# VectorE's order inside a chunk of the mLSTM heads of a two-layer hybrid decoder

## The edit

In the loop over the chunks VectorE's calls are reordered. The state update `dve_C` goes to the front, `dve_vw` ahead of `dve_columns` (the denominators), and `dve_k` ahead of `dve_hmt`. No call is added or dropped, and the other engines' programs keep their order.

```diff
         for c in range(NCH):
             c0, n, t, lo, s = chunk(c)
+            if c > 0:
+                dve_C(l, c - 1)
             dve_mask(l, c)
+            dve_vw(l, c)
             if c > 0:
                 dve_columns(l, c - 1)
-                dve_C(l, c - 1)
-            dve_vw(l, c)
+            if t < NTL - 1:
+                for h in next_heads(t, s):
+                    dve_k(l, t + 1, h)
             if c > 0:
                 dve_hmt(l, c - 1)
             if t < NTL - 1:
-                for h in next_heads(t, s):
-                    dve_k(l, t + 1, h)
                 if s == 1:
                     dve_gate_sums(l, t + 1)
                 if s == 2:
```

## What the kernel has to compute

```python
def mlstm_chunk(q, k, v, ig, logf, C0, n0, m0):
    ...
    s = jnp.einsum('bhtd,bhsd->bhts', q, k) * w_intra
    num = jnp.einsum('bhts,bhse->bhte', s, v) + w_inter[..., None] * jnp.einsum('bhed,bhtd->bhte', C0, q)
    den = jnp.sum(s, axis=-1) + w_inter * jnp.einsum('bhd,bhtd->bht', n0, q)
    h = num / jnp.maximum(jnp.abs(den), jnp.exp(-m))[..., None]
    ...
    C = decay[..., None, None] * C0 + jnp.einsum('bhs,bhse,bhsd->bhed', w_state, v, k)
    n = decay[..., None] * n0 + jnp.einsum('bhs,bhsd->bhd', w_state, k)
    return h, (C, n, m_last)
# in mixer:
    h = h * lax.rsqrt(jnp.mean(h * h, axis=-1, keepdims=True) + EPS) * W['g_mlstm_out'][l]...
    h_m = (jax.nn.sigmoid(o)... * h).reshape(B, T, D_MLSTM)
```

## Where the time went without the edit

| what | value |
|---|---|
| time, median of 3 runs | 2852.15 us (2851.72 to 2852.48) |
| the profiled execution's own time | 2851.62 us |
| its span, slowest core | 2850.5 us |
| spans of the 8 cores | 2847.2 to 2850.5 us |
| mean granted TensorE clock of the cores | 0.956 to 0.960 |
| TensorE matmul busy | 2621.4 us (92%) |
| VectorE busy | 1386.3 us (49%) |
| ScalarE busy | 815.0 us (29%) |
| GpSimd busy | 331.9 us (12%) |
| chain that ended last | PE 82%, DVE 7%, ACT 5%, issue 4% |

### Its profile

The page is one execution under the profiler, slowest core; times in us unless marked ns, Lnnn a source line. Parts: engine busy times, 40 slices in busy tenths (PEclk is TensorE's granted clock), DMA queues, the critical chain, the costliest instruction groups (busy, mean ns, idle before and its releaser), DMA issues.

```text
span 2850.5 us, 41049 instructions; the slowest of 8 cores (2847.2 to 2850.5 us)
## 1 busy us (share of the span) xinstructions
PE 2621.4 (92%) x14608; PEld 1247.1 (44%) x14608; DVE 1386.3 (49%) x2439; ACT 815.0 (29%) x1390; POOL 331.9 (12%) x498
## 2 busy tenths in 40 slices
PE   6899999865998999999999999998659989999997
PEld 2444444422444444444444444443235544444443
DVE  2333255675666354442444144466756655443426
ACT  3301115654444211111220101255545431101013
POOL 0000001242223000000000000022332210000000
PEclk9999999986999999999999999999779989999998
DMA  7422030023003533231212132100310144131203
GB/s 175 75 46 45 16 54 1 1 45 55 1 1 52 96 67 76 59 60 23 45 23 45 23 60 38 17 1 4 61 32 1 31 75 78 53 72 47 45 1 123
DMA packets 36614, 129.76 MB, mean 46 GB/s; under 512 B 8512, under 2 KB 8896, under 8 KB 28736
## 3 DMA queue, kind: packets, MB, share of 16 engines
q0 software_dynamic: 16640, 90.86, 19.1%
q1 hardware_dynamic: 19776, 36.27, 4.1%
HBM read 199.99 MB, written 17.98 MB: 76 GB/s over the span
## 4 chain that ended last, share of the span: by engine, by line
PE 82%; DVE 7%; ACT 5%; issue 4%; POOL 1%; DMA 0%; DVEq 0%; ACTq 0%; SPq 0%; POOLq 0%
PE ps L569 20%; PE ps L574 19%; PE ps L595 19%; PE ps L943 4%; PE ps L733 4%; PE ps L615 3%; PE ps L620 3%; PE ps L761 3%; PE ps L638 2%; PE ps L499 2%; DVE xn L1365 2%; DVE l_xc L1802 1%; DVE l_xc L1831 1%; PE ps L899 1%; PE ps L904 1%
## 5 line engine op out<-in xcount | busy, mean ns | idle before, releaser
L569 PE MATMUL ps<-xn,r 128*128 128x512 bf16 (+1 forms) x3040 | 615.1, 346 | 9.9 <-DVE xn L1365 7.4
L1388 DVE TENSOR_TENSOR f_h<-f_sg,ps 128x512 bf16<-128x512 f32 (+1 forms) x380 | 226.7, 597 | 794.8 <-PE ps L574 733.4
L574 PE MATMUL ps<-xn,r 128*128 128x512 bf16 (+1 forms) x3040 | 610.2, 344 | 0.0
L1031 ACT ACTIVATE f_sg<-ps 128x512 f32<-128x512 f32 (+1 forms) x380 | 199.1, 525 | 1267.2 <-PE ps L569 1149.5
L595 PE MATMUL ps<-f_h,f_r 128*128 128x512 bf16 (+1 forms) x3040 | 551.0, 344 | 1.1 <-DVE x L1410 0.9
L1410 DVE SCALAR_TENSOR_TENSOR x<-ps,x 128x512 f32<-128x512 f32 (+1 forms) x560 | 328.2, 599 | 212.1 <-PE ps L595 203.2
L569 PEld LDWEIGHTS ps<-xn,r 128*128 128x128 bf16 x3040 | 262.9, 99 | 300.3 <-issue 24.6
L574 PEld LDWEIGHTS ps<-xn,r 128*128 128x128 bf16 x3040 | 265.1, 98 | 288.8 <-issue 3.3
L595 PEld LDWEIGHTS ps<-f_h,f_r 128*128 128x128 bf16 x3040 | 261.0, 98 | 288.7 <-issue 1.7
L733 PE MATMUL ps<-xn,r 128*128 128x512 bf16 (+1 forms) x640 | 139.4, 376 | 38.6 <-ACT t_h L1292 9.9
L1365 DVE SCALAR_TENSOR_TENSOR xn<-x,vec,rs 128x512 bf16<-128x512 f32 (+1 forms) x240 | 156.8, 711 | 36.1 <-ACT rs L1003 36.1
(11 more groups left out here) (203 smaller groups left out, 2354.9 us busy)
## 6 DMA issues: line engine op xcount, KB each, us to landing
r<-wgu POOLq DMA_DIRECT2D x44, 1024.0 KB, 15.7
f_r<-wdn POOLq DMA_DIRECT2D x44, 512.0 KB, 10.1
r<-win POOLq DMA_DIRECT2D x8, 1024.0 KB, 13.3
s_F<-sCT SPq DMA_DIRECT2D x16, 512.0 KB, 5.1
oCT<-s_F SPq DMA_DIRECT2D x16, 512.0 KB, 2.8
yT<-x SPq DMA_DIRECT2D x4, 2048.0 KB, 8.8
x<-xT SPq DMA_DIRECT2D x3, 2048.0 KB, 13.4
r<-wlr POOLq DMA_DIRECT2D x4, 1024.0 KB, 13.2
```

What stands on the lines that cost most here:

```text
L569: i = pe.e.matmul(pg[:, 0:n], lhsT=wt[:, kc, jj * 128:(jj + 1) * 128], rhs=xn[:, kc, c0:c0 + n], start=(kc == 0), stop=(kc == NKC - 1))
L574: i = pe.e.matmul(pu[:, 0:n], lhsT=wt[:, kc, 256 + jj * 128:256 + (jj + 1) * 128], rhs=xn[:, kc, c0:c0 + n], start=(kc == 0), stop=(kc == ...
L1031: act.e.activation(out=sg[u % 2][:, 0:n], in_=ps[(b0 + 2 * u) % 7][:, 0:n], func=AF.Silu).then_inc(act.done, act.tick("sg", l, f, g, u))
L1388: dve.e.tensor_tensor(out=hg[:, jl, c0:c0 + n], in0=sg[u % 2][:, 0:n], in1=ps[(b0 + 2 * u + 1) % 7][:, 0:n], op=ALU.mult).then_inc(dve.don ...
```

## Timing with the edit

The edit cost 2.5% of the run time.

| | before | with the change |
|---|---|---|
| first measurement, median | 2852.23 us | 2922.08 and 2925.57 us: ratio 1.0248, 95% interval 1.0216 to 1.0281 |
| measured again later (experiment 5), median | 2851.9 us | 2868.1 us: ratio 1.0059, interval 1.0044 to 1.0073 |
| span of a core at full clock, median | 2849 us | 2865 us |
| the profiled execution of the first measurement: time, span | 2851.62, 2850.5 us | 2922.08, 2921.0 us |
| TensorE busy in it | 2621.4 us | 2674.7 us |

What follows compares the result with a forecast made beforehand. The prediction took TensorE's fixed order to set the end in the heads, with VectorE mattering where TensorE waits. Its terms, 27 - 9 + 3 = 21 us slower, gave 2873 us, range 2863 to 2882 us.

Steps and rivals of the forecast that it cites:

- The terms for the change itself: Heads stage, both layers: 27 us lost to the copy of `k`, 9 regained, 3 lost elsewhere, 21 us in sum.
- The numerator starts 1.6 us late in chunks 1, 2, 3, 4, 8 and 12: Heads, chunks without output projection: TensorE's numerator waits for `hn` behind the copy of `k`, starting 1.6 us late.
- Each such chunk loses 2.2 us, as the transposes wait on for the gated output: Same six chunks in each of two layers: transposes of `hmt` start 2.2 us late, 27 us in all.
- the 27: Heads of both layers: total delay in us from 12 chunks losing 2.2 us each.
- The value product ahead wins 9 us: Heads, two layers: waits for `vw` absorb delay in chunks 2 and 3 and halve in chunk 15, about 9 us.
- 3 us for later denominators and the late chunk 11: Heads: VectorE late in chunk 11, and later denominators hold ScalarE's reads and a bank of `k`; 3 us, estimated.

Runs made afterwards that it cites:

- experiment 5: The changed kernel as it is, measured again later on one chip against the kernel before: 2868.1 us, ratio 1.0059 (1.0044 to 1.0073).

## Review

### Why the prediction was wrong in the size and right in the direction

Between the kernel before and the first measurement of the changed one the slowest core became 71 us longer. Of these, 57 us came from stretches in which TensorE was granted 0.81 of its clock on some pairs of cores, and about 15 us from the change itself.

The main cause of what belongs to the change: TensorE's numerator of a chunk waits for the head output `hn` of the chunk behind, and the change puts `hn` behind VectorE's copy of `k`, which TensorE makes as its last product before the numerator. With that one move alone a core took 2869.9 us instead of 2849.3, with the move undone in the changed kernel 2845.4. With the whole change a core at full clock takes 2865 us and the kernel 2868.1 us, 0.59% (0.44 to 0.73) over the kernel before.

The first measurement, against which the forecast of 2873 us (2863 to 2882) stands, was 2922 us and up, a ratio of 1.0248. The step that failed is the silent one that TensorE would be granted the same clock in both kernels. In that measurement pairs of cores went at a granted clock of 0.81 for about 160 us, once or twice, and the pair with two such stretches ended at 2921 us where cores without one ended at 2864. That is 57 of the 71 us between the spans of the slowest cores. Measured again, the changed kernel showed no such stretch in the executions compared, and a delay of 14 us put into the kernel before by other means brought none either. So neither the order nor the lateness is enough to bring them. What started them in that measurement stays open. That it was the chip's condition at the time is a reading, and it was only argued: against it stands that in the first comparison all four executions of the changed kernel had such pairs, by the spans and clocks of their cores, and none of the four of the kernel before had one; for it, that none of the 34 executions compared later, of the changed kernel and of the five kernels tried beside it on two chips, had one.

The Trainium skill, page "TensorE: Matmul & The Clock Gate", section "Seeing it yourself", describes a peak-current limiter that takes a whole die to 13/16 of the clock once three of its cores run dense matmuls, and holds it while the load lasts. The level agrees with the 0.81 here. The rest does not: the kernel before runs all eight cores at 1.00 through its feed-forwards, in the changed kernel it was pairs of cores and not a die, and the clock came back after about 160 us in the middle of the same dense work. The measurement decides.

The terms for the change itself added up to 21 us, where a core at full clock became 16 us longer, and the later 2868.1 us lies inside the forecast's range. That this came so near is in part luck, since errors of several us in single terms offset each other.

Point by point:

- "The numerator starts 1.6 us late in chunks 1, 2, 3, 4, 8 and 12": nearly right. It waited 1.54 us in each of the first five and 1.09 us in chunk 12, 8.8 us a layer, and with the copy ahead in those chunks only the kernel was as slow as with the whole change (2868.4 against 2868.1 us).
- "Each such chunk loses 2.2 us, as the transposes wait on for the gated output": too high. They followed 0.86 us behind the numerator instead of 0.69, because the gating took 0.69 us and not the 1.12 read in the kernel before, and chunk 1 became 1.9 us longer. In layer 0 of the kernel before, each of the 14 gatings that overlapped GpSimd's conversion of the state to bf16 took 1.11 to 1.13 us, and the four others 0.68 to 0.69; with the change none overlapped it. The forecast took 6.4 us off the 27, for waits for the value product that would absorb a part. That leaves 20.6 us, and the move alone did cost 20.6 us, but by luck: those waits absorbed 1.6 us, and about 3 us of the cost are the clock, since behind the new waits TensorE fell to 1.2 GHz in chunk 4, where sixteen products took 5.00 us and not 3.62.
- "The value product ahead wins 9 us": the waits for it went altogether, 9.0 us a layer or 18 in all, twice what was forecast. But the same order made others: TensorE waited 3.2 us a layer more for the bank that ScalarE reads behind the denominators, 3.0 us for `hn` in chunk 16, and about 2 us behind the value product itself. Without the copy's move this half of the change left the heads 0.6 us longer in the first layer and 1.5 us longer in the second.
- "3 us for later denominators and the late chunk 11": the place of the bank was right and the size too small, over 6 us in two layers for the bank alone; chunk 11 became 0.6 us shorter, not longer.
- Not forecast: the clock at the end of the heads. TensorE is idle there and falls to 1.2 GHz. In the kernel before, the first eight products of the feed-forward still ran at that level (3.37 us); in the changed kernel, and in it with the copy of `k` put back, they ran at 2.4 GHz (1.73 us) in both layers. That is no fixed effect of the value product ahead: with the copy put back in the six chunks only, the second layer's products were at 1.2 GHz again (3.27 us). With about 3 us more gained before the second layer's heads, for which the cause was not sought, this turned the second half of the change into 3.9 us gained.

The sum that the prediction should have had is 20.6 for the copy's move and -3.9 for the rest, 16.7 us; the change measured 16.0 us a core.

### What to carry to other kernels

Before an operation is moved behind another on an in-order engine, list what the other one waits for: here a cheap copy of 0.69 us that waits for TensorE's last product turned a result made 3 us early into one made 1.5 us late, once in each chunk that had no further work of TensorE in between. A wait that a reorder takes away pays only if nothing else in the same chunk is ready to hold the engine, so count the waits that replace it (9.0 us a layer went and about as much came). And when cores of one execution differ by more than the waits explain, look at the granted clock of each core in slices, and measure again, before the difference is put down to the code.

### What the runs showed of the hardware

TensorE's granted clock has a level of 0.81 beside 1.00 and 0.50. It came and went on pairs of neighbouring cores (0 and 1, 4 and 5, 6 and 7) together, for about 160 us at a time. On cores 4 and 5 TensorE was busy all through (160.00 of 160.00 us in the second stretch). Each of these stretches began 5 to 7 us after the clock had come back to 1.00 from 0.50 behind an idle time. On cores 6 and 7 the clock fell to 0.50 within the stretch, in the idle time at the end of the heads, and came back to 0.81 and not to 1.00. At 0.81 eight 512-column products of the feed-forward took 2.10 us from start to start and at 1.00 they took 1.73.

The length of the half-clock time after one and the same idle pattern was not the same in kernels that differed only in what came before: eight products behind the idle time ahead of the feed-forward took 3.37 us in one and 1.73 us in the other, alike in all cores read. The gating of a head output on VectorE took 1.12 us where it overlapped GpSimd's 0.61 us conversion of the state from fp32 to bf16, and 0.69 us where it did not: 14 and 4 times in the first layer of the kernel before, never and 18 times with the change. The conversion beside the first of them, in the kernel before:

```profile
720.35 0.61 POOL L1952 CAST h_Cb<-h_C 128x516 bf16<-128x516 f32 x1
720.39 1.12 DVE L1690 TENSOR_TENSOR h_hm<-h_hn,h_so 128x512 bf16<-128x512 f32 x1 [0.17 <-POOL h_C L1948]
```

No run changed this overlap and nothing else.
